# Gathered expert rows: six buffers in place of eight, two query matrices loaded earlier, and products in four 64x64 tiles

## The diff under test

- The ring has six row buffers, and buffer and semaphore go by the row's number over the whole stage (`n % NROW`). Two of the eight places hold w_query1 now, which is loaded after the first attention's last scores, ahead of ada11; w_query2 takes the place of the chunk ring, and w_query3 slot 0.
- All 16 dot products of the chunks are done ahead of the first routing; before, four came behind it.
- In all pairs but the last, a row is multiplied in four matmuls on 64x64 tiles of the array, with the diagonal (64 columns wide) as the stationary operand and 512 columns of v as the moving one. The sums then have tokens on partitions, as 64-row halves; they are copied to SBUF and turned by `turn_sums` near the end, tile 1 in the last pair but one, tile 0 in the last pair. The last pair is multiplied as before.
- The copies of the sums and the norm of tile 0 lie some rows later in the last pair, and PSUM banks of the sums change.

```diff
 RING_CHUNKS = 4
-NROW = 8
+NROW = 6
 NPAIR = TT * PH
...
     out += wide("in_mg2", "in_mg3", "ada5", "ada6", "o_lru0", "ada8", "ada7", "ada9", "w_out1", "o_lru1", "w_out0", "ada10", "o_attn",
-                "ada11", "w_query0") + [("keys", 2048)]
-    out += wide("w_query1", "w_query2", "w_query3")
+                "w_query1", "ada11", "w_query0") + [("keys", 2048)]
+    out += wide("w_query2", "w_query3")
     out += wide("in2_0", "in2_1", "in2_2", "bda4", "in2_3", "bda5", "in2_4", "bda6", "in2_5", "bda7", "in2_6", "bda8", "in2_7", "bda9",
...
         pl += [(f"pq{h}", "A", [f"w_query{h // 2}"] if h % 2 else []), (f"sc{h}", "A", ["keys"] if h == PH - 1 else [])]
+    pl += [("ts2", "A", []), ("ts3", "D", []), ("ts0", "A", []), ("ts1", "D", [])]
     pl += [("acc0", "D", []), ("acc1", "D", []), ("ss3a", "D", []), ("acc2", "D", []), ("acc3", "D", []), ("ss3b", "D", [])]
...
              "ylb1": 2, "yab0": 3, "yab1": 4, "xb0": 2, "xb1": 3, "ss2b": 7, "pqc": 4, "ht2": 6, "ht3": 7, "scc": 5, "pqe": 4, "sce": 5, "xq0": 0, "xq1": 1, "xr0": 2, "xr1": 3, "ss4a": 6, "ss4b": 7,
-             "ss3a": 4, "ss3b": 5, "zq0": 6, "zk0": 7, "zv0": 3, "zq1": 4, "zk1": 0, "zv1": 1}
+             "acc0": 6, "acc1": 7, "acc2": 4, "acc3": 5, "ss3a": 0, "ss3b": 1, "zq0": 6, "zk0": 7, "zv0": 3, "zq1": 2, "zk1": 0, "zv1": 1}
     tail = {"rt0": 6, "xs1": 4, "rt1": 5, "hu0": 0, "hu1": 1, "hu2": 2, "hu3": 3, "pos": 7, "cnt": 6}
...
             banks.append(split[name])
-        elif name[:3] == "acc":
-            banks.append(int(name[3]))
+        elif name[:2] == "ts":
+            banks.append(int(name[2]))
         elif name[:2] in ("pq", "sc") and name[2:].isdigit():
...
     slot_of.update({"ada4": 3, "ada5": 4, "ada6": 5, "o_lru0": 3, "ada8": 0, "ada7": 4, "ada9": 5, "w_out1": 1, "o_lru1": 4, "w_out0": 0,
-                    "ada10": 2, "o_attn": 5, "ada11": 2, "w_query0": 2, "keys": 3, "w_query1": NSLOT + 3, "w_query2": 0, "w_query3": 1})
+                    "ada10": 2, "o_attn": 5, "ada11": 2, "w_query0": 2, "keys": 3, "w_query1": NSLOT, "w_query2": NSLOT + 3, "w_query3": 0})
     cycle = (1, 2, 3, 0, 4, 5)
...
     row_free = [sem(f"row{k}_free") for k in range(NROW)]
+    def row_landed(eng, n):
+        eng.wait_ge(row_in[n % NROW], 16 * (n // NROW + 1))
     route_step = sem("route_step")
...
     stage = view(6936, 256)
+    token_sums_at = view(2048, 2048, "p (i n) -> p i n", i=4)
+    ident64 = view(9088, 64)
     diag = view(7192, NROW * P, "p (k n) -> p k n", k=NROW)
...
-    row_at = [rows[:, k, :] for k in (2, 3, 1)] + [slabs[:, 4, k * 2 * D:(k + 1) * 2 * D] for k in range(2)]
+    row_at = [rows[:, 1, :]] + [slabs[:, 4, k * 2 * D:(k + 1) * 2 * D] for k in range(2)]
     row_at += [rows[:, 0, :]] + [slabs[:, 5, k * 2 * D:(k + 1) * 2 * D] for k in range(2)]
...
             if name == "w_query1":
+                sp.wait_ge(chunk_ready, INDEX["aS7"] + 1)
+            if name == "w_query2":
                 sp.wait_ge(ring_done, 4 * len(RING))
             if name == "in2_0":
-                sp.wait_ge(row_in[5], 16 * NPAIR * TOPK // NROW)
+                row_landed(sp, NPAIR * TOPK - 3)
             if name == "in2_1":
-                for k in range(NROW):
-                    sp.wait_ge(row_in[k], 16 * NPAIR * TOPK // NROW)
+                for n_row in range(NPAIR * TOPK - NROW, NPAIR * TOPK):
+                    row_landed(sp, n_row)
             if name in late[4:6]:
...
-        def expert_row(t, k, n, last_of_tile=False):
+        def expert_row(m, k, n, closes=False):
+            t = PAIRS[m][0]
             pe.wait_ge(diag_ready, n)
-            for c in range(DC):
-                ins = nc.tensor.matmul(ps[2 * t + c // 4][:, (c % 4) * P:(c % 4 + 1) * P], row_at[k][:, D + c * P:D + (c + 1) * P], diag[:, k, :],
-                                       start=False, stop=last_of_tile and c % 4 == 3)
-                if c == 0 and n == FIRST_CLOSED + 1:
+            if m == NPAIR - 1:
+                for c in range(DC):
+                    ins = nc.tensor.matmul(bank(f"acc{2 + c // 4}")[:, (c % 4) * P:(c % 4 + 1) * P], row_at[k][:, D + c * P:D + (c + 1) * P],
+                                           diag[:, k, :], start=False, stop=closes and c % 4 == 3)
+                    if c == 4 and n == FIRST_CLOSED + 1:
+                        done(ins)
+                    if c == 3 and closes:
+                        done(ins)
+                if closes:
                     done(ins)
-                if c == 3 and last_of_tile:
-                    done(ins)
-            if t == 1 and last_of_tile:
-                done(ins)
+                    return
             else:
-                ins.then_inc(row_free[k], 1)
+                for a in range(2):
+                    for b in range(2):
+                        ins = nc.tensor.matmul(ps[2 * t + a][64 * b:64 * b + 64, :], diag[64 * a:64 * a + 64, k, 0:64],
+                                               row_at[k][64 * a:64 * a + 64, D + 512 * b:D + 512 * (b + 1)],
+                                               start=False, stop=closes, tile_position=(64 * a, 64 * b))
+                        if a == 1 and b == 0 and n == FIRST_CLOSED - TOPK + 1:
+                            done(ins)
+                        if a == 0 and b == 1 and closes:
+                            done(ins)
+            ins.then_inc(row_free[k], 1)
+        def turn_sums(t, opened):
+            for b in range(2):
+                out = begin(f"acc{2 * t + b}")
+                if opened:
+                    nc.tensor.matmul(out[:, :], zero, cst[:, 0:512], start=True, stop=False)
+            for a in range(2):
+                wait_emptied(pe, f"ts{2 * t + a}")
+                for q in range(4):
+                    for b in range(2):
+                        half = slice(64 * b, 64 * b + 64)
+                        last = nc.tensor.matmul(bank(f"acc{2 * t + b}")[:, q * P + 64 * a:q * P + 64 * a + 64],
+                                                token_sums_at[half, 2 * t + a, q * P:(q + 1) * P], ident[half, half],
+                                                start=not opened, stop=not opened, tile_position=(64 * b, 0))
+                        if not opened and a == 1 and q == 3:
+                            done(last)
...
                 n = m * TOPK + r
-                expert_row(PAIRS[m][0], r % NROW, n + 1, last_of_tile=m >= NPAIR - 2 and r == TOPK - 1)
-                if m == NPAIR - 1 and r == 4:
+                expert_row(m, n % NROW, n + 1, closes=m >= NPAIR - 3 and r == TOPK - 1)
+                if m == NPAIR - 2 and r == 3:
+                    turn_sums(1, True)
+                if m == NPAIR - 1 and r == 3:
+                    turn_sums(0, False)
+                if m == NPAIR - 1 and r == 7:
                     sum_tile(0, 2)
...
                 n = m * TOPK + r
-                k, col = r % NROW, n % 32
+                k, col = n % NROW, n % 32
                 h, j = divmod(n - QUERY_ROW, 2 * TOPK)
...
                     scores_out(h)
-                if m == NPAIR - 1 and r == 3:
+                if m >= NPAIR - 2 and r == 1:
+                    name = "ts2" if m == NPAIR - 2 else "ts0"
+                    freed(A(token_sums_at[:, int(name[2]), :], take(name)[:, :], ACT.Copy))
+                if m == NPAIR - 1 and r == 6:
                     squares_tile(0, 2)
-                if m == NPAIR - 1 and r == 8:
+                if m == NPAIR - 1 and r == 9:
                     root_tile(2, 0)
-                if m == NPAIR - 1 and r == 10:
+                if m == NPAIR - 1 and r == 11:
                     modulated(2, 0)
...
                     act.wait_ge(row_free[k], n // NROW)
-                A(diag[:, k, :], ident, ACT.Copy, scale=wexp[:, col:col + 1]).then_inc(diag_ready, 1)
+                if m == NPAIR - 1:
+                    A(diag[:, k, :], ident, ACT.Copy, scale=wexp[:, col:col + 1]).then_inc(diag_ready, 1)
+                else:
+                    A(diag[:, k, 0:64], ident64, ACT.Copy, scale=wexp[:, col:col + 1]).then_inc(diag_ready, 1)
             if 1 <= m < NPAIR - 2:
...
                 n = m * TOPK + r
-                k = r % NROW
+                k = n % NROW
                 if n == 8:
                     pool.wait_ge(index_ready, 2)
-                if n == 3:
+                if n == 1:
                     pool.wait_ge(slab_loaded[SLOT[SLAB_AT["o_lru1"]]], slab_value[SLAB_AT["o_lru1"]])
                     pool.wait_ge(chunk_ready, INDEX["ylb1"] + 1)
-                if n == 5:
+                if n == 3:
                     pool.wait_ge(chunk_ready, INDEX["yab1"] + 1)
-                if n == 6:
+                if n == 4:
                     pool.wait_ge(slab_loaded[SLOT[SLAB_AT["o_attn"]]], slab_value[SLAB_AT["o_attn"]])
...
-        def ring_dots(count, row=crow2):
+        def ring_dots(count):
...
                 dve.wait_ge(ring_in[j % RING_CHUNKS], 16 * (j // RING_CHUNKS + 1))
```

(23 more changed lines are left out.)

## The program it belongs to

```python
def peer_ffn(h, w_query, sub_keys, expert_u, expert_v):
    ...
        q = (xt @ w_query).reshape(TOKEN_BLOCK, PEER_HEADS, 2, PEER_HALF)
        s = jnp.einsum('thpd,hpnd->thpn', q, sub_keys, preferred_element_type=jnp.float32)
        s_top, i_top = lax.top_k(s, K)
        cand = (s_top[:, :, 0, :, None] + s_top[:, :, 1, None, :]).reshape(TOKEN_BLOCK, PEER_HEADS, K * K)
        cand_idx = (i_top[:, :, 0, :, None] * N_KEYS + i_top[:, :, 1, None, :]).reshape(TOKEN_BLOCK, PEER_HEADS, K * K)
        best, pos = lax.top_k(cand, K)
        idx = jnp.take_along_axis(cand_idx, pos, axis=-1)
        g = jax.nn.softmax(best, axis=-1)
        u = expert_u[idx]
        v = expert_v[idx]
        act = jax.nn.gelu(jnp.einsum('td,thkd->thk', xt, u))
        return jnp.einsum('thk,thkd->td', (g * act).astype(xt.dtype), v)
```

## Where the time went without the edit

| | |
|---|---|
| time, median of 3 runs | 1563.24 us (1561.99 to 1564.54) |
| profiled execution, its own time | 1565.34 us |
| span of the profile | 1563.5 us |
| TensorE busy | 1425.0 us (91%) |
| VectorE busy | 863.8 us (55%) |
| ScalarE busy | 492.6 us (32%) |
| GpSimd busy | 303.9 us (19%) |
| DMA, mean over the span | 381 GB/s |
| chain that ended last | PE 59%, DMA 23%, DVE 12%, ACT 3% |

### One profiled run, no edit

One profiled execution on the slowest core, in us unless ns is written; L12 is line 12 of the kernel. 1 busy time (PEld: TensorE's weight loads), 2 busy tenths in 40 slices (PEclk: granted clock), 3 DMA queues, 4 the chain that ended last, 5 costly groups with the idle time before them and its releaser, 6 DMA issues.

```text
span 1563.5 us, 25569 instructions
## 1 busy us (share of the span) xinstructions
PE 1425.0 (91%) x10080; PEld 1156.9 (74%) x10080; DVE 863.8 (55%) x2331; ACT 492.6 (32%) x1298; POOL 303.9 (19%) x277
## 2 busy tenths in 40 slices
PE   9999999998988888888888799999999999988887
PEld 7888999997888888888878748889755555444444
DVE  6678878878686767777775535722452222211212
ACT  2356323554444444444443411320211111111111
POOL 0000012454444444444455200000000000000000
PEclk9999999999999999999999999999999999999999
DMA  9956969999999999999999977677599999999997
GB/s 369 405 208 263 380 241 421 407 409 421 420 421 419 416 421 420 421 418 415 416 421 421 410 297 309 277 292 305 219 419 426 433 430 426 435 431 428 432 432 297
DMA packets 63828, 596.08 MB, mean 381 GB/s; under 512 B 7152, under 2 KB 8816, under 8 KB 16368
## 3 DMA queue, kind: packets, MB, share of 16 engines
q1 hardware_dynamic: 24416, 317.34, 48.9%
q0 software_dynamic: 39312, 277.37, 42.9%
HBM read 593.63 MB, written 1.05 MB: 380 GB/s over the span
## 4 chain that ended last, share of the span: by engine, by line
PE 59%; DMA 23%; DVE 12%; ACT 3%; issue 2%; POOL 0%; DVEq 0%; SPq 0%; POOLq 0%
PE bank L1120 15%; PE bank L773 12%; DMA weight_slabs<-in_w_moe 12%; DMA weight_slabs<-in_expert_uv,work 9%; PE bank L1329 5%; PE bank L1299 4%; PE bank L1179 3%; PE bank L1006 3%; DVE weight_slabs L2265 2%; PE bank L1358 2%; PE bank L921 2%; DMA gathered_rows<-in_expert_uv,work 2%; PE bank L1059 1%; DVE gathered_rows L2265 1%; PE bank L1345 1%
## 5 line engine op out<-in xcount | busy, mean ns | idle before, releaser
L1120 PE MATMUL bank<-work,gathered_rows 128*128 128x128 f32 x2048 | 260.7, 285 | 45.2 <-ACT work L1639 45.2
L1120 PEld LDWEIGHTS bank<-work,gathered_rows 128*128 128x128 f32 x2048 | 252.8, 200 | 55.8 <-ACT work L1639 52.6
L1120 PE MATMUL bank<-work,weight_slabs 128*128 128x128 f32 x2048 | 256.8, 283 | 36.9 <-ACT work L1639 36.9
L1120 PEld LDWEIGHTS bank<-work,weight_slabs 128*128 128x128 f32 x2048 | 248.7, 198 | 45.4 <-ACT work L1639 43.4
L2265 DVE CUSTOM_DVE_ANT_0 weight_slabs<-weight_slabs,work 128x1024 f32<-128x1024 f32 x128 | 155.4, 1224 | 76.6 <-DMA weight_slabs<-in_expert_uv,work 74.7
L2265 DVE CUSTOM_DVE_ANT_0 gathered_rows<-gathered_rows,work 128x1024 f32<-128x1024 f32 x128 | 155.0, 1223 | 73.6 <-DMA gathered_rows<-in_expert_uv,work 72.9
L1733 POOL DMA_INDIRECT weight_slabs<-in_expert_uv,work x128 | 155.6, 1216 | 176.2 <-PE bank L1120 172.2
L1733 POOL DMA_INDIRECT gathered_rows<-in_expert_uv,work x128 | 138.9, 1085 | 191.9 <-PE bank L1120 162.8
L773 PE MATMUL bank<-hT,weight_slabs 128*128 128x256 f32 x768 | 168.8, 380 | 0.0
L773 PEld LDWEIGHTS bank<-hT,weight_slabs 128*128 128x128 f32 x768 | 145.3, 190 | 21.5 <-issue 2.1
L2532 DVE COPY work<-bank 128x512 f32<-128x512 f32 x32 | 22.1, 691 | 242.9 <-PE bank L1287 242.9
(11 more groups left out here) (419 smaller groups left out, 1787.1 us busy)
## 6 DMA issues: line engine op xcount, KB each, us to landing
weight_slabs<-in_slabs SPq DMA_DIRECT2D x44, 2048.0 KB, 10.2
weight_slabs<-in_w_moe SPq DMA_DIRECT2D x19, 4096.0 KB, 31.1
weight_slabs<-in_w_moe SPq DMA_DIRECT2D x25, 2048.0 KB, 25.4
gathered_rows<-in_w_moe SPq DMA_DIRECT2D x9, 4096.0 KB, 34.5
dots_ring<-in_w_moe SPq DMA_DIRECT2D x10, 2048.0 KB, 32.1
weight_slabs<-in_slabs SPq DMA_DIRECT2D x16, 512.0 KB, 12.3
dots_ring<-in_slabs POOLq DMA_DIRECT2D x16, 512.0 KB, 7.5
gathered_rows<-in_slabs SPq DMA_DIRECT2D x8, 512.0 KB, 13.1
```

Source lines behind the costliest of these rows:

```text
L1120: ins = nc.tensor.matmul(ps[2 * t + c // 4][:, (c % 4) * P:(c % 4 + 1) * P], row_at[k][:, D + c * P:D + (c + 1) * P], diag[:, k, :], start ...
```

## Timing with the edit

The kernel now needs 2.8% more time.

The changed kernel took 1606.73 us (median of 3 runs, 1606.53 to 1611.46) against 1563.24 us: a ratio of 1.0285, 95% interval 1.0271 to 1.0300, so 43 us slower. The profiled execution spans 1609.6 us.

What follows compares the result with a forecast made beforehand. It took DMA, not TensorE, to bound the kernel through the gathers. Query matrices -10 us, delayed first routing +1.5 and thinner first rows +3 gave -5.5 us, so 1557.5 us, range 1548 to 1567.

Steps and rivals of the forecast that it cites:

- these bubbles: Ring of six row buffers, lasting 15 us where eight lasted 20: some bubbles likely where VectorE routes between dot products; no size given.
- a thinner start: First rows of the gathers, VectorE busy 85.9 of 104 us: fewer buffers and less other traffic fill the queue, some 3 us lost.
- a median flight of 11.8 us: Gathers in the eight-buffer ring: of the 20 us it lasted, a median of 11.8 us was flight.
- The strongest way to the other side: Six buffers run dry during VectorE's routing, 1 us at each of 14 later pairs, 5 at the start: 1573 us; slower had 0.20.
- The query matrices: Two matrices, 4.2 MB, moved from the stretch with DMA full into the slack before it: 10 us gained.
- A delay of 1.5 us: First routing: one or two dot products moved ahead, 1.2 us each, delay it by about 1.5 us.
- The tiles: A row's matmuls on TensorE fall from 2.0 to 0.9 us; the 1.1 us gained only shortens a buffer's hold.

## Afterwards

### Why the prediction was wrong

The prediction was 1557.5 us, a gain of 5.5 us; the kernel took 1606.73, a loss of 43.

**The main cause.** It is the cut from eight row buffers to six. With the 64x64 tiles alone the kernel took 1566.68 us; with the ring cut to six and nothing else changed in it, 1611.57 us, 45 us more. VectorE leaves the rows alone for up to some 6 us at a time when it routes (503.13 to 509.07 us in the trace); landed rows then wait in their buffers. A buffer's hold, from a row's landing to the issue of the next gather into it, reaches 9.8 us, and six buffers last only 6 x 2.51 = 15.1 us at full rate. That leaves 5.3 us for a gather, whose flight from issue to landing was 5.4 us at the shortest, and 8.08 us for the one issued right behind that burst. So gathers are issued too late, and DMA runs low behind the routing: 310 GB/s in the 8 us behind the burst named, 395 in place of 419 over the middle of the stage (340 to 880 us). With the routing of the later pairs left out, six buffers gave 418 GB/s and 1580.02 us; with seven buffers and the routing in place it was 418 GB/s and 1567.84 us.

**The step that failed.** The prediction saw that the ring would last 15 us in place of 20 and that bubbles were likely where VectorE routes, but its sum gave these bubbles nothing; it had 3 us for a thinner start alone. Of two kernels with the tiles, the one with six buffers landed row 40 (of the 256 rows, counted from 0) 13 us later than the one with eight, where the 3 us were meant, and lost another 26 us between rows 40 and 235, where the sum had no term. In all the smaller ring cost 45 us in place of 3.

It had compared the 15 us with a median flight of 11.8 us. That number says little: with DMA full, a flight shrinks with the ring (medians of 13.8, 11.3 and 10.1 us with the tiles and eight, seven and six buffers). What had to be compared with the 15 us was the longest hold plus the flight of a gather that finds no other on its way. Both could be read in the trace of the kernel before: its holds reached 12.5 us, with up to 5.9 us of waiting for VectorE in them, and its first gather, the shortest flight of the stage, took 5.6 us. Even with 2 us off the hold for the tiles, 10.5 + 5.6 us is over 15.1.

**The strongest way to the other side** was named rightly (six buffers run dry in the routing), but priced at 1 us for each of 14 pairs and 5 us at the start, 19 us in all, which gave 1573 us. A single microsecond a pair was too little; the whole change lost 27 us between rows 40 and 235, and 12 more ahead of row 40, the late start among them.

**The query matrices.** The 10 us from two matrices moved out of the full stretch were worked out for a stage that DMA bounds. With six buffers DMA no longer bounds it all: its share from 236 to 340 us was 0.93 and it moved 361 GB/s. From the issue of the first gather to the landing of row 40 the whole change took 132.7 us, and the same six buffers with tiles but with the old order of queries and dot products 135.3 us. So the two together brought 2.6 us in place of 10 in these two traces, and the later start took them back; the times of the two kernels can't be told apart (ratios 1.0271 to 1.0300 and 1.0283 to 1.0326). Whether the earlier matrices would pay with seven or eight buffers was not tried.

**The start.** A delay of 1.5 us was forecast, and the first gather came 4.4 us later (233.1 against 228.7 us). VectorE waited 4.84 us for a chunk of the ring, as the dot product moved ahead needs a chunk reloaded after an earlier one. With the query matrix loaded later the wait was still 3.55 us, so the early load explains about 1.3 us of it. The late start is not the main cause: with the old order and six buffers the first gather came at 228.5 us, and the kernel still took 1611.57 us.

**The tiles.** That they don't set the end was right for eight buffers: 1566.68 us, a ratio of 1.0015. Their size was close at the full clock only: the eight TensorE records of one row took 1.09 us there (0.9 forecast) and 1.35 us on average, so the gain on 2.0 us a row was about 0.7 us and not 1.1. That the shorter hold counts only where the ring is short was right too: the mean hold fell from 8.3 to 6.3 us with eight buffers and bought nothing, and with six buffers the tiles were worth 8 us (1619.70 us without, 1611.57 with them).

**Two pages that bear on it.** The Trainium skill, Perfetto Trace Analysis, section Optimization Strategy, says that the same gap coming back on the engine that should be saturated can mean too few buffers; this case agrees: with six buffers 40 of the 195 landings between rows 40 and 235 came over 2.7 us behind the one before, against 6 in the kernel before. The Trainium skill, DMA: Bandwidth & Descriptors, section Anatomy of one DMA — SWDGE (gpsimd) path, fits one transfer as 2.0 us plus bytes / 436 GB/s, which makes an estimate of 4.4 us for 1.05 MB. The shortest flight measured here was 5.4 us, and the measurement decides.

### What to carry to other kernels

Before a ring of buffers is cut, read three numbers from the trace: the time of one transfer at full rate, the longest hold of a buffer (from landing to the next issue) and the flight of a transfer that finds no other on its way, such as the first of the stage; in a full queue even the shortest flight is longer (7.3 us here against 5.6). Buffers x transfer less the longest hold must leave more than that flight. Here 7.6 us and more went with the full rate, 5.3 us did not; what lies between was not tried. Means and medians hide the step, which lay between seven buffers (1567.84 us) and six (1611.57 us). Judge a stage that DMA should fill by GB/s, as the busy share hides the loss: 0.99 went with 395 GB/s, 1.01 with 419.

### What the runs showed of the hardware

The products of one row took two times. Lines of the changed kernel's timeline for TensorE, one from a stretch in which it was fed steadily, one behind the routing shown above:

```profile
605.57 1.09 PE L1144 MATMUL bank<-weight_slabs,work 64*64 64x512 f32 x8
...
511.29 1.98 PE L1144 MATMUL bank<-weight_slabs,work 64*64 64x512 f32 x8 [3.95 <-ACT work L1688]
```

The granted clock was 0.71 from 504 to 512 us and 0.65 in the 8 us behind: full speed (2.4 GHz) for a part, half of it (1.2 GHz) for the rest. The first line ran at full speed, the second at half. Ahead of the second TensorE had idled for 3.95 us; but the clock had already been at half from 504.0 to 507.4 us, before that, and fell again at 510.8 us. So this backlog of the routing was worked off at the lower clock. The tiles took the mean granted clock from 0.95 to 0.82 with eight buffers; that the idling which they add is the cause was not shown by itself. With eight buffers the whole of the tiles, this included, cost 0.15%. How much of the 45 us it adds with six was not tried, but six buffers without the tiles, at a clock of 0.92, were slower still (1619.70 us).

A packet that counts as busy isn't always moving at full speed. Between rows 40 and 235 the packets of 8 KB took a median of 309 ns after and 312 before, but 979 of 24,927 took over 400 ns, against 114 of 24,992; their excess, spread over the 16 engines, is 22.6 us against 2.9. They count as busy time, and so the share of DMA stayed near 1 while it moved less. They are no small part of the loss: some 20 us more of slow packets stand beside 27 us lost in that stretch. They go with the thin queue behind the routing: with six buffers and that routing left out, 75 of 25,020 packets took over 400 ns, and with seven buffers and the tiles 232 of 25,003. What holds such a packet was not tried.
